# Where the picked rows of peer_v are weighted and summed: all on TensorE instead of a share on VectorE

## The edit

Every v pick, in full passes and in the folded one, is taken by ScalarE (diagonal) and TensorE (two matmuls of 128x512). VectorE adds none of them to `h_c`; it only adds the two banks to `h_c` at the end of the pass, as before. Order and number of gathers, ring, diagonal buffers and plan are the same.

```diff
 def on_tensor(k):
 
-    slot = k // PER_SLOT + LAG
-    if 23 <= slot < 43:
-        return k % 4 == 0
-    if 46 <= slot < 50:
-        return False
-    if 53 <= slot < 65:
-        return k % 4 != 3
-    return k % 2 == 0
+    return True
...
-FOLDED = Schedule(PICKS // 2, lambda k: k % 2 == 0)
+FOLDED = Schedule(PICKS // 2, on_tensor)
...
                     if peer:
 
-                        wait_used(v, *last_add)
+                        if last_add is not None:
+                            wait_used(v, *last_add)
                         wait_used(v, "v", sched.tensor_picks[-1])
```

## What the kernel has to compute

```python
def peer(x, w_q, sub_keys, u_tab, v_tab):      # cut; per block of 128 tokens
    q = (xb @ w_q).reshape(PEER_TB, PEER_HEADS, 2, PEER_DQ // 2)
    s = jnp.einsum('thcd,cnd->thcn', q, keys32)
    ...                                        # top-16 of each half, top-16 of the pairs
    e = i1 * N_KEYS + i2                       # 128 rows of the tables per token
    gate = jax.nn.softmax(cv, axis=-1)
    a = jnp.einsum('thkd,td->thk', jnp.take(u_tab, e, axis=0), xb)
    wgt = gate * jax.nn.gelu(a, approximate=False)
    return jnp.einsum('thk,thkd->td', wgt, jnp.take(v_tab, e, axis=0))
```

## The kernel as it stood

| what | value |
|---|---|
| time, median of 3 | 4430.49 us (4420.76 to 4430.8) |
| span of the profiled execution | 4446.2 us |
| PE (TensorE matmul) busy | 2995.1 us, 67% |
| DVE (VectorE) busy | 3329.5 us, 75% |
| POOL (GpSimd) busy | 2797.1 us, 63% |
| ACT (ScalarE) busy | 853.4 us, 19% |
| DMA moved | 1454.21 MB, mean 327 GB/s |

### One profiled run, no edit

The page is one execution under the profiler, slowest core; times in us unless marked ns, Lnnn a source line. Parts: engine busy times, 40 slices in busy tenths (PEclk is TensorE's granted clock), DMA queues, the critical chain, the costliest instruction groups (busy, mean ns, idle before and its releaser), DMA issues. The chain is left out here.

```text
span 4446.2 us, 39840 instructions
## 1 busy us (share of the span) xinstructions
PE 2995.1 (67%) x12882; PEld 2055.5 (46%) x12882; DVE 3329.5 (75%) x6429; ACT 853.4 (19%) x1663; POOL 2797.1 (63%) x2350
## 2 busy tenths in 40 slices
PE   6736566765777576786678576877688575756556
PEld 5634343543455354554355354554365344535222
DVE  3477878777977787687877887787868785687764
ACT  2112111221122111221122112221122112211111
POOL 1037766577657865677657855676657764686674
PEclk9868788987988788987888888878898797878777
DMA  5269998999999998999899998989899999999996
GB/s 178 90 232 365 331 373 321 370 318 359 348 343 355 313 380 308 369 323 363 321 361 337 341 380 303 375 309 375 311 379 329 353 347 260 373 326 372 270 378 243
DMA packets 632283, 1454.21 MB, mean 327 GB/s; under 512 B 64528, under 2 KB 344016, under 8 KB 632080
## 3 DMA queue, kind: packets, MB, share of 16 engines
q0 software_dynamic: 313344, 1140.99, 70.2%
q1 hardware_dynamic: 317424, 305.92, 21.0%
q10 hardware_dynamic: 1312, 4.72, 0.3%
HBM read 1441.69 MB, written 9.51 MB: 326 GB/s over the span
## 5 line engine op out<-in xcount | busy, mean ns | idle before, releaser
L484 POOL DMA_INDIRECT ring<-peer_u,idx_c x1061 | 1354.5, 1277 | 681.6 <-issue 339.3
L1425 DVE CUSTOM_DVE_ANT_0 ring<-ring,xn_c 128x1024 f32<-128x1024 f32 x1088 | 1349.6, 1259 | 489.8 <-DMA ring<-peer_u,idx_c 440.6
L484 POOL DMA_INDIRECT ring<-peer_v,idx_c x1088 | 1235.5, 1136 | 676.5 <-PE bank L1032 354.6
L1032 PE MATMUL bank<-ring,diag 128*128 128x512 f32 x1920 | 1125.8, 723 | 616.7 <-DMA ring<-peer_v,idx_c 565.6
L1433 DVE SCALAR_TENSOR_TENSOR h_c<-ring,wgt,h_c 128x1024 f32<-128x1024 f32 x608 | 800.5, 1317 | 179.8 <-DMA ring<-peer_v,idx_c 173.5
L1032 PEld LDWEIGHTS bank<-ring,diag 128*128 128x128 f32 x1920 | 401.7, 226 | 1130.1 <-DMA ring<-peer_v,idx_c 730.3
L796 PE MATMUL bank<-aT,wring 128*128 128x128 f32 x4608 | 617.0, 300 | 156.0 <-DMA wring<-w_in 68.6
L796 PEld LDWEIGHTS bank<-aT,wring 128*128 128x128 f32 x4608 | 605.2, 215 | 213.7 <-DMA wring<-w_in 75.3
L800 PE MATMUL bank<-wring,aT 128*128 128x256 f32 (+1 forms) x1440 | 383.5, 428 | 121.7 <-DMA wring<-w_in 68.6
L800 PEld LDWEIGHTS bank<-wring,aT 128*128 128x128 f32 x1440 | 308.4, 218 | 210.8 <-DMA wring<-w_in 85.2
L752 ACT ACTIVATE diag<-ident,wgt 128x128 f32<-128x128 f32 x480 | 178.8, 393 | 300.2 <-PE bank L1032 223.0
(11 more groups left out here) (264 smaller groups left out, 3042.1 us busy)
## 6 DMA issues: line engine op xcount, KB each, us to landing
wring<-w_in SPq DMA_DIRECT2D x108, 1024.0 KB, 15.1
wring<-peer_wq SPq DMA_DIRECT2D x72, 1024.0 KB, 20.4
wring<-w_out SPq DMA_DIRECT2D x36, 1024.0 KB, 18.0
wring<-w_ple_gate SPq DMA_DIRECT2D x36, 1024.0 KB, 13.7
wring<-w_in SPq DMA_DIRECT2D x18, 1056.0 KB, 7.8
ring<-peer_v,idx_c POOLq DMA_INDIRECT x1088, 6.9
ring<-peer_u,idx_c POOLq DMA_INDIRECT x1061, 7.3
wring<-w_ple_proj SPq DMA_DIRECT2D x18, 512.0 KB, 15.0
```

Of the source, the lines that this page charges most:

```text
L484: pool.indirect_dma_start(out=ring[0:rows, n % RING, :], out_offset=None, in_=t["peer_" + kind], in_offset=bass.IndirectOffsetOnAxis(ap=id ...
L1032: last = pe.matmul(YB[g][0:peer, :], diag[0:peer, m % DIAGS, 0:peer], ring[0:peer, r, 512 * g:512 * g + 512], start=(m == 0), stop=(m == l ...
L1425: v.tensor_tensor_reduce(out=row, in0=row, in1=xn_c[0:peer, :], scale=1.0, scalar=0.0, op0=ALU.mult, op1=ALU.add, accum_out=dots[0:peer, k ...
```

## Forecast, written ahead of the run

The prediction took the gathers to bound the kernel, with TensorE, near its limit after the change, holding up the ring. To about 4430 us it added 18 us for each of 8.5 passes, 155 us: 4590 us, range 4420 to 4800.

## On the chip

The edit hardly moved the run time (-0.46%).

The kernel with all picks on TensorE takes 4404.49 us (median; 4393.06 to 4415.06) against 4426.43 us (4410.88 to 4444.56) for the kernel before in the same comparison. The ratio is 0.9954, with a 95% interval of 0.994 to 0.9968: faster by 0.46%, where slower by 3.6% (4590 us against 4430) was forecast.

The account below looks back on a forecast made before the run.

Parts of the forecast that it names:

- VectorE's relief: Whole kernel: 608 adds, 800.5 us, leave VectorE, 79% busy in the middle 1000 us; no time gain given in the sum.
- the way to the other side: Whole kernel: VectorE held up dots and stages, clock goes to full, gathers near peak; 4330 us; faster by over 0.3% got 0.18.
- 155 us for TensorE: Full passes: in-order TensorE reaches stages late, holding up ScalarE, next diagonals and ring; 18 us for each of 8.5 passes.
- The added busy time: TensorE, whole span: 608 picks at 1.88 to 2.35 us add 1140 to 1430 us, reaching 4140 to 4420 of 4446 us.
- a reason to stop short of 100%: TensorE: a higher clock gives some of the sum back, so it ends near its limit rather than far over it.
- 135 to 170 us: A middle pass of some 480 us: about 72 more picks add this to TensorE's about 340 us busy, making 475 to 510 us.
- the stretch with attention: Stretches where TensorE was busy 36 of 40 us and three picks in four were VectorE's: the added work cannot fit.
- a loss of 18 us over 8.5 passes: Every pass alike: TensorE's late stages cost 18 us each, 155 us in all.
- The waits for a TensorE pick to free its buffer: GpSimd at the 8-buffer ring: already waits 356 us in 136 places; a late TensorE holds up the ring; no size given.
- The strongest rival of the forecast: Whole kernel: VectorE held up dots and stages; full clock shrinks TensorE's 4140 to about 3700 us; 4330 us; faster got 0.18.

## Looking back

### Why the prediction was wrong

**The main cause.** The change is a trade of two costs that are nearly equal. Moving 608 picks to TensorE costs 83 to 96 us, and freeing VectorE of 608 adds returns 104 to 116 us; each of these is known to some 17 to 20 us. With the adds cut to 8 columns and TensorE left as before, the kernel took 4308.04 us against 4429.79 us (ratio 0.9738). With all picks on TensorE and VectorE still making 608 adds of the same size, it took 4507.87 us (ratio 1.0188). The change itself, ratio 0.9954, is the difference: 2.16% of cost against 2.62% of relief.

**The step that failed: VectorE's relief was priced at nothing.** The forecast named 800.5 us of adds taken off an engine that was 79% busy over 1000 us (two passes) in the middle, and then put no term for it in its sum; it appeared only as the way to the other side. The runs showed 104 to 116 us in its place. In four of the eight full passes the attention runs over eight blocks of keys (in the others over two or four). In such a pass, before the change, VectorE had 48.11 us of work in 55.50 us of one stretch and 44.96 us in 55.70 us of another. In the program's order each add there comes ahead of dot products, whose buffers GpSimd waits for, and of steps of the other stages. VectorE's own idle time ahead of dot products, for rows that hadn't landed, rose from 440.6 to 937.6 us: it is no longer the one that is late. That the relief is mostly VectorE's time, and not its hold on GpSimd's gather instructions, is shown by the kernel in which sums over one tile (1217 ns) stood in for the adds (1262 ns): it kept 1.88% of their 2.34%. By which wait this time reaches the end isn't shown. The waits of GpSimd for a dot product fell from 355.2 to 238.1 us with the change, but with the adds cut alone only to 327.7 us, in a kernel that was 2.62% faster.

**A term that was too large: 155 us for TensorE.** The measured price is 83 to 96 us. That alone would not have turned the sign: 4430 us and 96 us are 4526 us. The added busy time was taken as 1140 to 1430 us, and came out as 676 us. The forecast did say that the clock would rise, but used it only as a reason to stop short of 100%. It gives back time on everything that TensorE does: a pick fell from 2.35 to 1.86 us, so the 480 old picks lost 232 us, and the unchanged rest fell from 1869 to 1645 us. In a pass of eight key blocks TensorE went from 355.5 us busy (of 492.3) to 434.8 us (of 495.2), +79 us, where 135 to 170 us had been added.

In three successive eighths of one such pass the granted clock was 0.82, 0.89 and 0.75 before, with TensorE busy 45.2 of 55.5, 38.1 of 48.4 and 29.5 of 55.7 us, and 1.00 in all three after, the upper of its two levels (2.4 GHz) throughout. Over the whole span it rose from 0.822 to 0.946. The Trainium skill says in "TensorE: Matmul & The Clock Gate", What's actually happening, that the throttled state is the default and activity releases it. This trace agrees: the clock went up by 0.124 with 676 us more of TensorE's busy time.

**What held.** In the stretch with attention it was forecast that the work wouldn't fit. In passes over eight key blocks it doesn't: TensorE was busy 57.85 of 58.60 us and 54.01 of 55.50 us at full clock, and these two eighths took 3.1 and 7.1 us longer than before. But it is so only there. The forecast spread a loss of 18 us over 8.5 passes. Only four of the eight full passes run over eight key blocks, and these paid for most of the added picks: 50 of 63 us where the adds were made as well, 91 of 97 us where they were cut or gone, 13 to 23 us for each pass. In the passes over four key blocks the added picks cost nothing that shows, and with the adds gone these two were 21.8 and 12.6 us shorter than before. The waits for a TensorE pick to free its buffer grew as forecast, from 356.4 to 564.5 us, yet 208 us more of such waits go with a shorter run, as the other consumer's waits and the gather instructions shrank by 255 us.

**The strongest rival of the forecast** (VectorE was what held things up, TensorE's clock goes up and its time to about 3700 us, total 4330 us) was right on VectorE and on TensorE's time, 3671.3 us, and was 74 us too low: its 100 us of gain are near the relief of 104 to 116 us alone, without the 83 to 96 us that TensorE's picks cost even at the higher clock.

**Not shown.** Changing the split only in the attention's slots gave 0.9987 (0.9964 to 1.0011) and only outside them 0.9998 (0.9978 to 1.0018), so how the gain divides by slot stays open.

### What to carry to other kernels

When work moves between two engines that feed the same ring, write down two prices, what the giver's relief is worth and what the receiver's load costs. Here VectorE was 75% busy and an add of 1.32 us on it was worth 0.17 to 0.19 us of run time (104 to 116 us over 608), and a pick of 1.86 us on TensorE cost 0.14 to 0.16 us: busy time was a poor measure of either, and the sign hung on the difference, 0.46%. Price added TensorE work at the clock that it will raise, for the old work too, and look for the stretch where TensorE is then busy all the time: here four passes of eight paid for most of it.

### What was not expected of the hardware

GpSimd's gather instructions depend on what VectorE does. With no VectorE instruction beside them they took 0.94 us and never over 0.96 us (190 gathers of the kernel before). Beside a dot product, which reads two tiles of SBUF, 61% of the u gathers took over 1.3 us. In a kernel with all picks on TensorE, VectorE made a sum over one tile in place of each former add. Gathers that overlapped most with such a sum took 1.04 to 1.07 us on average, and of the 393 that started while one was under way none took over 0.98 us. Gathers that overlapped most with an add of two tiles took 1.23 to 1.48 us on average (v and u gathers of the kernel before, and of one with all picks on TensorE and adds of two tiles made as well). The Trainium skill, "SBUF — State Buffer", Who interferes with whom, says that a VectorE instruction with two inputs in SBUF contends with a GpSimd instruction that reads SBUF, and that one with at most one such input, outside the two-port modes, doesn't. The trace agrees: 1.23 to 1.48 us beside two inputs, near the 0.94 us of an idle VectorE beside one. Its share in the time is small at most: where sums replaced adds, 126 us less of gather time went with 0.46% of the run, and the intervals of the two kernels overlap.

Cutting the columns of a pick to a quarter didn't cut TensorE's time on it to a quarter. With all 1088 picks on TensorE at a quarter of their columns, a matmul record took 362 ns, where the full ones took 607 ns, and the mean granted clock was 0.763 instead of 0.946. The kernel (4330.63 us, ratio 0.9801) was no faster than the one with 480 full picks on TensorE and the adds cut, at a clock of 0.834 (4308.04 us, ratio 0.9738).
